# The residual as the start value of the experts' accumulators, and a last norm read from PSUM

**Profile.** How to read it: one execution, slowest core, us unless ns; L and a number is a source line. 1 busy time by engine, 2 the same in 40 slices (tenths; PEclk the granted TensorE clock), 3 DMA queues, 4 the chain that set the end, 5 groups by cost and what they waited for, 6 DMA issues and landing times.

```text
span 1221.1 us, 20581 instructions
## 1 busy us (share of the span) xinstructions
PE 1154.0 (95%) x8864; PEld 930.8 (76%) x8864; DVE 606.3 (50%) x766; ACT 443.6 (36%) x530; POOL 52.8 (4%) x37
## 2 busy tenths in 40 slices
PE   6999999997989989999999999999798799999996
PEld 6999998997767749999999999888696544444443
DVE  5554456698544366545454662676585411111114
ACT  6343335642531136333334332665743211111112
POOL 0000000350032100000000000000000000000000
PEclk9999998998989999999999999999999699999999
DMA  9656565453655653656552442433155489999991
GB/s 344 206 181 197 174 198 163 139 171 105 241 215 176 238 189 131 198 173 199 177 189 88 138 148 95 138 104 104 38 171 208 173 330 423 423 421 422 422 422 57
DMA packets 119845, 254.30 MB, mean 208 GB/s; under 512 B 6097, under 2 KB 91361, under 8 KB 107234
## 3 DMA queue, kind: packets, MB, share of 16 engines
q1 hardware_dynamic: 116464, 248.53, 56.7%
q10 hardware_dynamic: 3314, 4.78, 1.1%
HBM read 252.24 MB, written 1.06 MB: 207 GB/s over the span
## 4 chain that ended last, share of the span: by engine, by line
PE 87%; DVE 8%; ACT 4%; issue 1%; DMA 0%; ACTq 0%; DVEq 0%
PE ps L637 51%; PE ps L618 33%; ACT arena L1282 2%; PE ps L625 1%; DVE ring_r L1765 1%; PE ps L1086 1%; DVE arena L2035 1%; DVE arena L1911 1%; ACT arena_r L1282 1%; ACT L1282 1%; DVE arena L1907 0%; DVE arena L1917 0%; DVE x L2196 0%; DVE arena L1914 0%; DMA cst<-in_consts 0%
## 5 line engine op out<-in xcount | busy, mean ns | idle before, releaser
L637 PE MATMUL ps<-hall_r,arena_r 128*128 128x256 f32 x1664 | 303.6, 283 | 2.7 <-DVE hall_r L1771 1.9
L1765 DVE TENSOR_TENSOR ring_r<-ring,arena_r 128x2048 fp32r<-128x2048 f32 x90 | 205.9, 2291 | 195.3 <-ACT arena_r L1282 193.1
L637 PE MATMUL ps<-arena_r 128*128 128x256 f32 (+1 forms) x1280 | 289.5, 321 | 6.0 <-DVE arena_r L2146 5.7
L637 PEld LDWEIGHTS ps<-hall_r,arena_r 128*128 128x128 f32 x1664 | 260.9, 191 | 5.1 <-issue 1.7
L637 PE MATMUL ps<-hall_r,ring_r 128*128 128x256 f32 x880 | 249.8, 284 | 0.0
L1282 ACT ACTIVATE arena_r<-ring 128x2048 fp32r<-128x2048 f32 x100 | 190.6, 1913 | 162.0 <-PE ps L637 152.5
L618 PE MATMUL ps<-arena 64*64 64x32 f32 (+10 forms) x2432 | 236.3, 309 | 3.7 <-issue 1.5
L637 PEld LDWEIGHTS ps<-arena_r 128*128 128x128 f32 x1280 | 211.8, 189 | 24.9 <-DVE arena_r L2146 6.1
L1282 ACT ACTIVATE arena<-ps 128x512 f32<-128x512 f32 (+4 forms) x146 | 85.7, 600 | 393.4 <-PE ps L637 210.2
L618 PEld LDWEIGHTS ps<-arena 128*64 128x64 f32 (+3 forms) x2432 | 148.1, 147 | 86.7 <-issue 75.5
L637 PEld LDWEIGHTS ps<-hall_r,ring_r 128*128 128x128 f32 x880 | 167.8, 191 | 0.9
(11 more groups left out here) (205 smaller groups left out, 933.4 us busy)
## 6 DMA issues: line engine op xcount, KB each, us to landing
ring<-in_w_in SPq DMA_DIRECT2D x35, 1024.0 KB, 5.1
ring<-in_w_exp_gate SPq DMA_DIRECT2D x32, 1024.0 KB, 11.9
arena<-in_w_exp_down SPq DMA_DIRECT2D x32, 1024.0 KB, 11.5
ring<-in_w_mod SPq DMA_DIRECT2D x24, 1024.0 KB, 5.6
ring<-in_ffn_gate SPq DMA_DIRECT2D x22, 1024.0 KB, 5.3
ring<-in_ffn_up SPq DMA_DIRECT2D x22, 1024.0 KB, 5.4
ring<-in_ffn_down SPq DMA_DIRECT2D x22, 1024.0 KB, 5.0
ring<-in_w_exp_up SPq DMA_DIRECT2D x16, 1024.0 KB, 14.4
```

Of the source, the lines that this page charges most:

```text
L637: m = pe.matmul(out_, w[i], h[j], start=start and i + j == 0, stop=stop and j == 1, skip_group_check=group)
L1765: tt(lo(n), slot(n), hi(n), ALU.subtract).then_inc(S("w_lo"), 1)
```

**Timings so far.**

| what | us |
|---|---|
| measured, median of 3 runs (lowest to highest) | 1222.18 (1222.1 to 1230.9) |
| the profiled execution: its own time / its span | 1223.93 / 1221.1 |
| TensorE busy, share of the span | 1154.0, 95% |
| the products that set banks 4 to 7 to zero, start and length | 964.94, 5.95 |
| eight pairs of experts, first gate product to end of last down | 976.35 to 1205.45 |
| last copies to `y_e`, ScalarE 0.60 and VectorE 0.69, side by side | from 1205.52 |
| last down product to end of span | 15.6 |

**Task.**

```python
def rmsnorm(x, g):
    x32 = x.astype(jnp.float32)
    y = x32 * lax.rsqrt(jnp.mean(x32 * x32, axis=-1, keepdims=True) + EPS)
    return (y * g.astype(jnp.float32)).astype(x.dtype)
...
    def expert_step(acc, xs):
        w1e, w3e, w2e, ge = xs
        y = (jax.nn.silu(t @ w1e) * (t @ w3e)) @ w2e
        return acc + ge[:, None] * y, None
    acc, _ = lax.scan(expert_step, jnp.zeros_like(t), (w1, w3, w2, gates))
...
        x_lat = x_lat + g2 * hier_moe(h2_l, ...)
    return rmsnorm(x_lat, final_g)
```

**Change tried.** Banks 4 to 7 are started with products of the identity and `x` in place of zeros. The gate row is multiplied in as the down outputs go to `y_e`; VectorE does both halves, one after the other, and ScalarE none. The scatter goes half by half, tile within half, and in its last round signals after each of its four products. ScalarE squares each quarter from PSUM; the first half's sum becomes the bias of the root. VectorE scales from PSUM with the last norm's gain, which now comes by a broadcast DMA into `gb[:, 0]` (512 KB, issued after `x4` is done) and no longer by two products into PSUM. Each tile is stored as it is ready.

```diff
             expert_pair(0, 0, True)
+            sp.wait_ge(*W("x4_done", 4))
+            sp.dma_start(gb[:, 0, :], a["rows"][:, 0:D].broadcast_to([P, D])).then_inc(S("final_gain"), 16)
...
-            sp.wait_ge(*W("final", 2))
             for t in range(TT):
+                sp.wait_ge(*W("final", t + 1))
                 sp.dma_start(out[t * P:(t + 1) * P, :], xn[:, t, :]).then_inc(S("stored"), 16)
...
-            for b in range(4):
-                m = mm(ps[:, 4 + b, :], zero_blk, cst[:, 0:512], stop=False, group=True)
+            for t in range(TT):
+                for h in range(2):
+                    m = mm(ps[:, 4 + 2 * t + h, :], ident, x[:, t, h * 512:(h + 1) * 512], stop=False, group=True)
             m.then_inc(S("gathered"), 1)
...
             def scatter(i, sem=None):
 
-                pe.wait_ge(*W("y_kept_v", i + 1))
-                pe.wait_ge(*W("y_kept_a", i + 1))
                 pe.wait_ge(*W("pick_t", i + 1))
-                for t in range(TT):
-                    for h in range(2):
+                for h in range(2):
+                    pe.wait_ge(*W("y_kept_v", i * 2 + (h + 1)))
+                    for t in range(TT):
                         m = mm(ps[:, 4 + 2 * t + h, :], pick_t[:, t, :], y_e[:, h * 512:(h + 1) * 512], start=False,
                                stop=False, group=True)
-                    if sem:
-                        m.then_inc(S(sem), 1)
+                        if sem:
+                            m.then_inc(S(sem), 1)
...
             scatter(n_r * (E // 2), "moe_sum")
-
-            for h in range(2):
-                m = mm(ps[:, h, :], ones[0:1, :], row_f[:, h * 512:(h + 1) * 512])
-            m.then_inc(S("final_gain"), 1)
...
-                act.wait_ge(*W("w_used", i * 12 + (N_EXP + 12)))
-                f(y_e[:, 0:512], ps[:, 2, :], ACT.Copy).then_inc(S("y_kept_a"), 1)
 
             fetch(ACT.Sqrt)
-            for t in range(TT):
-                act.wait_ge(*W("x5_done", 2 * (t + 1)))
-                f(gated[:, t, :], x[:, t, :], ACT.Square, accum_out=ssum[:, t:t + 1]).then_inc(S("n6_ss"), 1)
...
+            for h in range(2):
+                for t in range(TT):
+                    n = 2 * h + t + 1
+                    act.wait_ge(*W("moe_sum", n))
+                    f(gated[:, t, h * 512:(h + 1) * 512], ps[:, 4 + 2 * t + h, :], ACT.Square,
+                      accum_out=halves_ss[:, 2 * h + t:2 * h + t + 1]).then_inc(S("n6_ss"), 1)
+                    act.wait_ge(*W("n6_ss", n))
+                    if h == 0:
+                        f(half_mean[:, t:t + 1], halves_ss[:, t:t + 1], ACT.Identity, scale=1.0 / D,
+                          bias=EPS_COL).then_inc(S("n6_mean"), 1)
+                    else:
+                        act.wait_ge(*W("n6_mean", t + 1))
+                        f(rstd[:, t:t + 1], halves_ss[:, 2 + t:3 + t], ACT.Sqrt, scale=1.0 / D,
+                          bias=half_mean[:, t:t + 1]).then_inc(S("n6_root"), 1)
...
                 v.wait_ge(*W("w_used", i * 12 + (N_EXP + 12)))
-                v.tensor_copy(y_e[:, 512:1024], ps[:, 3, :]).then_inc(S("y_kept_v"), 1)
-            add_gated("x5_done", 1, 4)
-            v.wait_ge(*W("final_gain", 1))
+                for h in range(2):
+                    s = slice(h * 512, (h + 1) * 512)
+                    tt(y_e[:, s], ps[:, 2 + h, :], gb[:, 1, s], ALU.mult).then_inc(S("y_kept_v"), 1)
+            v.wait_ge(*W("final_gain", 16))
             for t in range(TT):
                 v.wait_ge(*W("n6_root", t + 1))
                 link(v.reciprocal(rstd[:, t:t + 1], rstd[:, t:t + 1]))
-                stt(xn[:, t, :].rearrange("p (b n) -> p b n", b=2), x[:, t, :].rearrange("p (b n) -> p b n", b=2),
-                    rstd[:, t:t + 1], ps[:, 0:2, :], ALU.mult, ALU.mult).then_inc(S("final"), 1)
+                stt(xn[:, t, :].rearrange("p (b n) -> p b n", b=2), ps[:, 4 + 2 * t:6 + 2 * t, :], rstd[:, t:t + 1],
+                    gb[:, 0, :].rearrange("p (b n) -> p b n", b=2), ALU.mult, ALU.mult).then_inc(S("final"), 1)
```

More of the change, by code:

```diff
@@ L170, in build @@
             "pe_rms": [("sbo_ms", 2), ("y_mean", 2), ("y_var", 2)],
-            "pe_tail": [("dft_1", 4), ("heads_ss", 4), ("dft_2", 2), ("logits", 1), ("places", 1), ("moe_sum", 2),
-                        ("final_gain", 1)],
+            "pe_tail": [("dft_1", 4), ("heads_ss", 4), ("dft_2", 2), ("logits", 1), ("places", 1), ("moe_sum", 4),
+                        ],
                         "dve_mix": [("cum", 2), ("kk_raw", 4), ("bonus_prod", 1), ("kk_unit", 1), ("b_bar", 1), ("k_bar", 1),
@@ L402, in build @@
         w_end = small[:, 0:16].rearrange("p (k c) -> p k c", k=4)
+        halves_ss, half_mean = small[:, 0:4], small[:, 4:6]
         ssum, rstd = small[:, 16:18], small[:, 18:20]
@@ L601, in _ @@
             pool.wait_ge(*W("x4_done", 4))
-            pool.memset(y_e, 0.0).then_inc(S("y_kept_v"), 1)
+            pool.memset(y_e, 0.0).then_inc(S("y_kept_v"), 2)
             pool.memset(pick_t, 0.0).then_inc(S("pick_t"), 1)
-            pool.memset(zero_blk, 0.0).then_inc(S("zeros"), 1)
         @block.tensor
@@ L1187, in _ @@
             mm(ps[:, 1, 32:48], ones, sel[:, 1, :], start=False).then_inc(S("places"), 1)
-            pe.wait_ge(*W("zeros", 1))
             pe.wait_ge(*W("x4_done", 4))
-            for b in range(4):
-                m = mm(ps[:, 4 + b, :], zero_blk, cst[:, 0:512], stop=False, group=True)
+            for t in range(TT):
+                for h in range(2):
+                    m = mm(ps[:, 4 + 2 * t + h, :], ident, x[:, t, h * 512:(h + 1) * 512], stop=False, group=True)
             m.then_inc(S("gathered"), 1)
             def scatter(i, sem=None):
-                pe.wait_ge(*W("y_kept_v", i + 1))
-                pe.wait_ge(*W("y_kept_a", i + 1))
                 pe.wait_ge(*W("pick_t", i + 1))
-                for t in range(TT):
-                    for h in range(2):
+                for h in range(2):
+                    pe.wait_ge(*W("y_kept_v", i * 2 + (h + 1)))
+                    for t in range(TT):
                         m = mm(ps[:, 4 + 2 * t + h, :], pick_t[:, t, :], y_e[:, h * 512:(h + 1) * 512], start=False,
                                stop=False, group=True)
-                    if sem:
-                        m.then_inc(S(sem), 1)
+                        if sem:
+                            m.then_inc(S(sem), 1)
             def expert_weight(m, i):
@@ L1242, in _ @@
                 pe.wait_ge(*W("picked", i + 2))
-                pe.wait_ge(*W("y_kept_v", i + 1))
-                pe.wait_ge(*W("y_kept_a", i + 1))
+                pe.wait_ge(*W("y_kept_v", i * 2 + 2))
                 gather()
@@ L1704, in _ @@
             f(rt(9, 2), rt(8, 2), ACT.Exp).then_inc(S("route_exp"), 1)
-            act.wait_ge(*W("y_kept_v", 1))
-            act.sem_inc(S("y_kept_a"), 1)
             act.wait_ge(*W("rounds", 1))
@@ L1726, in _ @@
                 f(hs_t, ps[:, 0, :].rearrange("p (k n) -> p k n", k=4), ACT.Copy).then_inc(S("hs_t"), 1)
-                act.wait_ge(*W("w_used", i * 12 + (N_EXP + 12)))
-                f(y_e[:, 0:512], ps[:, 2, :], ACT.Copy).then_inc(S("y_kept_a"), 1)
             fetch(ACT.Sqrt)
-            for t in range(TT):
-                act.wait_ge(*W("x5_done", 2 * (t + 1)))
-                f(gated[:, t, :], x[:, t, :], ACT.Square, accum_out=ssum[:, t:t + 1]).then_inc(S("n6_ss"), 1)
-                act.wait_ge(*W("n6_ss", t + 1))
-                f(rstd[:, t:t + 1], ssum[:, t:t + 1], ACT.Sqrt, scale=1.0 / D, bias=EPS_COL).then_inc(
-                    S("n6_root"), 1)
+            for h in range(2):
[12 more added lines that the diff above has]
+                          bias=half_mean[:, t:t + 1]).then_inc(S("n6_root"), 1)
         @block.vector
@@ L2186, in _ @@
             v.wait_ge(*W("gates_kept", 16))
[L2188 to L2198, removed]
+            for t in range(TT):
+                v.wait_ge(*(W("w_used", N_O2 + 4) if t else W("tile_0", 4)))
+                for h in range(2):
+                    s = slice(h * 512, (h + 1) * 512)
+                    link(tt(gated[:, t, s], ps[:, 2 * t + h, :], gb[:, 0, s], ALU.mult))
+                    tt(x[:, t, s], x[:, t, s], gated[:, t, s], ALU.add).then_inc(S("x4_done"), 1)
             norm_rows("n5")
```

**Outcome.** The edit hardly moved the run time (-0.47%).

| | before | after |
|---|---|---|
| measured, median of 20 runs each | 1223.34 | 1218.69 |
| ratio of the two, 95% interval | | 0.9953 (0.9941 to 0.9965) |
| span of the profiled execution | 1221.1 | 1216.3 |
| first `y_e` pass after the last down product, to the end of the span | 15.58 | 10.74 |

The kernel is faster by 0.47% (0.35 to 0.59%), about 5.7 us by the ratio and 4.65 us by the medians. The two traces differ by 4.8 us, and all of it lies in the last line of the table: from 1205.52 to 1221.1 before, from 1205.56 to 1216.3 after. A part of what the ratio gives beyond that lies outside the span: over 20 runs of the changed kernel the measured time was 1.79 us longer than the span in the mean (1.73 to 1.86), over 23 runs of the kernel before 2.18 us (1.74 to 3.55). What these 0.4 us are, the runs do not show.

A forecast was written before the change was run, and what follows sets the result against it. TensorE was taken to bound the expert stage, 28.6 us per pair, unchanged; the gain is the tail, 2.9 to 3.2 us less. 1222.2 less 3.1 gives 1219.1 us, between 1217.8 and 1221.6.

The forecast's parts named there:

- the loop would not change: Expert loop: TensorE busy for all 28.6 us of a pair; VectorE's second half about 0.7 us later, no change before last scatter.
- identity products cost what the zero products cost: Start of the accumulators: the four identity products have the shape of the four zero products they replace, so no change.
- the broadcast of the gain might stall the first pair: Strongest way to a slower end: 0.5 MB broadcast delays first pair's down weights, some 5 us lost against 3 gained, 1224.5 us.
- The step on the stores' landing: End of kernel: second store goes at about 1213.9 in place of 1217.1, and its landing takes what it took before.
- The step on ScalarE: Tail: about 0.8 us per quarter's square with accumulator read, 0.3 for the small step; quarters done at 8.6, 9.8, 10.9, 12.1.
- the gain's two products left no mark: Tail: removing the gain's two broadcast products changes nothing, as they were beside the path.

**Why the prediction had the place right and the size too small.**

The forecast was 1219.1 us, 3.1 below 1222.2. The median of 20 runs is 1218.69, inside the range of 1217.8 to 1221.6, but the gain is larger: 4.8 us in the traces, 0.35 to 0.59% in the runs against a forecast of 0.25%. That the time came so near is in part luck: the 1222.2 it starts from was the median of three runs, and over twenty the kernel before has 1223.34. The measured ratio applied to 1222.2 gives 1216.4, below the range.

**The main cause** is a shorter serial path behind the last down product. From the first pass over the last outputs to the end of the span it took 15.58 us and takes 10.74. Steps from one kernel to the next, each run on the chip, add up to that (each tail from one trace, each step good to about 0.1 us, and each priced in this order):

| made in this order | the tail after it, us | change |
|---|---|---|
| kernel before | 15.58 | |
| gate row multiplied in with the copies | 13.62 | -1.96 |
| gain by a broadcast DMA, not by products behind the last scatter | 13.24 | -0.38 |
| residual in the accumulators, squares and scaling from PSUM | 11.88 | -1.36 |
| each tile stored as it is ready | 10.56 | -1.32 |
| quarters in place of whole tiles (the change whole) | 10.74 | +0.18 |

So 3.3 us come from the eight VectorE passes that left (4 gate products, 4 adds), 0.4 from the gain's products behind the scatter, and 1.3 from one moved wait ahead of a store. The last figure is borne out from both sides: with both stores held back, the changed kernel's tail is 12.15 us, 1.41 longer; with the early store alone, that of the kernel before is 14.22, 1.36 shorter.

**That the loop would not change: right.** It was argued that VectorE's later second half hides behind the next pair's gate and up products. A pair took 28.6 us before and after, with TensorE busy for all of it.

**That identity products cost what the zero products cost: right to about 0.1 us.** 5.91 us against 5.95, and the first gate product at 976.39 against 976.35. In the other traces zeros took 5.64 to 5.79 us and identity products 5.88 to 5.90.

**That the broadcast of the gain might stall the first pair: it did not.** It was issued at 943.22, behind the first pair's twelve weight loads of 1 MB, and landed 18.8 us later, before TensorE took the first pair up at 976.

**The step on the stores' landing failed.** The prediction moved the second store by 3.2 us (its sum used 3.1) and gave its landing the time it had before. But in the kernel before, the second store was issued 0.4 us behind the first and its data stood behind the first's: 1.05 MB moved in one stretch of 2.7 us, and the time from the second issue to the end, 3.9 us, held about 0.9 us of the other store's data. Issued 1.4 us behind the first, as in the changed kernel, the second ended 3.0 us after its issue. That is 0.9 us of gain that the sum left out. With both stores held until both tiles were scaled, and nothing else altered, the second store of the changed kernel leaves only about 0.4 us later, and yet the end came 1.41 us later. The Trainium skill says in "DMA: Bandwidth & Descriptors", under "Queues, rings and completion order", that each transfer engine takes the descriptors of one ring in order. The traces agree: the data of the two stores is one stretch where they are issued 0.4 us apart, and two stretches with a pause of at least 0.25 us where the kernel before got the early store alone and they are 1.6 us apart.

**The step on ScalarE was mis-sized.** The prediction took 0.8 us for a quarter's square with its accumulator read plus 0.3 for the small step, 1.1 to 1.2 in all. Measured, one square follows the last by 0.90 to 0.92 us, for the next square starts 0.2 us after the small step does. So VectorE began to invert tile 0's root at 1210.39 and not at 1210.9, and the last scaling ended at 1213.26 and not at 1213.9: 0.64 us, of which 0.5 are ScalarE's and the rest is the second inversion, which overlaps the first scaling. With the 0.9 us of the landing and the forecast 3.2 this gives 4.7, the trace's difference but for 0.1.

**That the gain's two products left no mark: right for the kernel before, where they were done at 1211.88 and first used at 1213.8, but not a property of the products.** With the gate row alone moved into the copies, VectorE waited 0.62 us for them, and taking them away then gave 0.38 us. In the changed kernel they would have cost more, by an estimate from its trace: the scatter ends at 1210.0, the products take 1.98 us, and the first scaling, which needs them, starts at 1210.59.

**What to carry to other kernels.**

Where two stores end a kernel, model them as one transfer path and not as two latencies. Here, for two of 0.5 MB, the end came 4.4 us after the first issue or 3.0 us after the second, whichever was later. So the first should leave as soon as its part is done: that one wait was worth 1.3 us, as much as the four adds over half rows (1.36). Work that lies beside the path must be priced again after each cut, as the gain products show. Before splitting a norm finer to overlap it with its producer, check whether the producer can finish one whole tile first: whole tiles in that order were as good as quarters (10.56 us against 10.74), with half as many small steps.

When a change is 5 us of 1220 and the part ahead of the stage in question varies by 3 us from trace to trace, compare a stretch inside each trace. By the whole span, moving the gate row alone looked worth 2.7 us (1218.4 against 1221.1), which was just what full price for four VectorE passes would give; inside the tail it was worth 1.96.

**What the runs showed of the hardware that was not expected.**

A store of 0.5 MB to device memory has about 0.8 us from its issue to the first byte and 0.8 to 0.9 us from the last byte to the end of the span, with 1.3 us of data between, at about 400 GB/s. The Trainium skill, in "DMA: Bandwidth & Descriptors", under "Anatomy of one DMA", puts the fixed cost of a DMA on the GpSimd path at about 2.0 us and most of it behind the last byte; on the SyncE queue of this kernel the part before the first byte is about as long as the part behind the last. What the part behind the last byte consists of, these traces do not tell.

ScalarE's square of 1024 columns from PSUM takes 1.02 us, against 1.06 from SBUF, so reading the accumulators in place cost ScalarE nothing.
